# First expert's pick ahead of the round count, and a last norm by tiles with four stores

**Profiler page.** One profiled execution on the slowest core, in us unless ns is written; L12 is line 12 of the kernel. 1 busy time (PEld: TensorE's weight loads), 2 busy tenths in 40 slices (PEclk: granted clock), 3 DMA queues, 4 the chain that ended last, 5 costly groups with the idle time before them and its releaser, 6 DMA issues.

```text
span 1901.9 us, 25969 instructions
## 1 busy us (share of the span) xinstructions
PE 1812.3 (95%) x8318; PEld 1440.6 (76%) x8318; DVE 1366.9 (72%) x1702; ACT 1105.6 (58%) x1644; POOL 176.7 (9%) x208
## 2 busy tenths in 40 slices
PE   9999999989999999999999899999999999999997
PEld 6777777777888787777777677777777777777775
DVE  5644676757554675467665678888888888888897
ACT  5554454535444455545444467777777777777775
POOL 2520003101000045000200100000000000000100
PEclk9999999999999999999999899999999999999999
DMA  8555525436555467352443599999999999999994
GB/s 276 189 194 205 177 89 166 161 128 211 178 196 181 145 207 266 124 177 89 153 147 133 176 309 363 360 367 364 364 360 367 362 359 365 365 361 363 362 369 169
DMA packets 309494, 470.55 MB, mean 247 GB/s; under 512 B 15632, under 2 KB 226448, under 8 KB 309424
## 3 DMA queue, kind: packets, MB, share of 16 engines
q1 hardware_dynamic: 296560, 422.84, 65.3%
q0 software_dynamic: 12720, 46.73, 7.2%
q10 hardware_dynamic: 144, 0.07, 0.0%
HBM read 441.79 MB, written 27.79 MB: 247 GB/s over the span
## 4 chain that ended last, share of the span: by engine, by line
PE 82%; DVE 9%; ACT 4%; issue 3%; DMA 1%; POOL 1%; DVEq 0%; ACTq 0%; POOLq 0%; SPq 0%
PE ps L1787 25%; PE ps L1789 23%; PE ps L1788 23%; PE ps L1946 4%; DVE w_lo L359 3%; PE ps L1973 2%; ACT w_hi L354 2%; PE ps L1961 1%; PE ps L1997 1%; DVE hT_lo L1138 1%; DMA raw<-in_w_in_dram 1%; PE ps L1896 1%; DMA raw<-in_mem_wo_dram 1%; DVE x L1283 1%; DVE oT_lo L1693 1%
## 5 line engine op out<-in xcount | busy, mean ns | idle before, releaser
L359 DVE TENSOR_TENSOR w_lo<-raw,w_hi 128x1024 fp32r<-128x1024 f32 (+1 forms) x630 | 749.0, 1225 | 193.9 <-ACT w_hi L354 185.9
L354 ACT ACTIVATE w_hi<-raw 128x1024 fp32r<-128x1024 f32 (+1 forms) x630 | 633.9, 1047 | 241.2 <-PE ps L1789 227.0
L1787 PE MATMUL ps<-w_hi,oT_hi 128*128 128x512 f32 (+1 forms) x840 | 339.7, 404 | 15.0 <-DVE oT_lo L1693 9.8
L1789 PE MATMUL ps<-w_hi,oT_lo 128*128 128x512 f32 (+1 forms) x840 | 328.4, 391 | 0.0
L1788 PE MATMUL ps<-w_lo,oT_hi 128*128 128x512 f32 (+1 forms) x840 | 327.5, 390 | 0.0
L1787 PE MATMUL ps<-w_hi,hT_hi 128*128 128x512 f32 (+1 forms) x752 | 301.8, 401 | 18.2 <-DVE S L1370 4.6
L1789 PE MATMUL ps<-w_hi,hT_lo 128*128 128x512 f32 (+1 forms) x752 | 294.2, 391 | 0.0
L1788 PE MATMUL ps<-w_lo,hT_hi 128*128 128x512 f32 (+1 forms) x752 | 294.0, 391 | 0.0
L359 DVE TENSOR_TENSOR w_lo<-raw_late,w_hi 128x1024 fp32r<-128x1024 f32 x176 | 207.4, 1221 | 22.8 <-ACT w_hi L354 22.8
L1787 PEld LDWEIGHTS ps<-w_hi,oT_hi 128*128 128x128 f32 x840 | 158.1, 188 | 64.6 <-issue 16.2
L1787 PEld LDWEIGHTS ps<-w_hi,hT_hi 128*128 128x128 f32 x752 | 142.3, 189 | 61.8 <-issue 12.4
(11 more groups left out here) (253 smaller groups left out, 1887.4 us busy)
## 6 DMA issues: line engine op xcount, KB each, us to landing
raw<-in_moe_w_gate_dram SPq DMA_DIRECT2D x128, 512.0 KB, 5.1
raw<-in_moe_w_up_dram SPq DMA_DIRECT2D x128, 512.0 KB, 7.0
raw<-in_moe_w_down_dram SPq DMA_DIRECT2D x96, 512.0 KB, 5.7
raw_late<-in_moe_w_down_dram SPq DMA_DIRECT2D x80, 512.0 KB, 5.7
raw<-in_w_in_dram SPq DMA_DIRECT2D x72, 512.0 KB, 4.6
raw_late<-in_moe_w_gate_dram SPq DMA_DIRECT2D x48, 512.0 KB, 5.7
raw_late<-in_moe_w_up_dram SPq DMA_DIRECT2D x48, 512.0 KB, 7.4
raw<-in_mem_wkv_dram SPq DMA_DIRECT2D x32, 512.0 KB, 4.5
```

The lines of the kernel that those rows point to most:

```text
L354: nc.scalar.activation(w_hi[:, hi_slot(us), 0:w], raw_of(us), ACT.Copy).then_inc(s_hi, 1)
L359: nc.vector.tensor_tensor(w_lo[:, hi_slot(us), 0:w], raw_of(us), w_hi[:, hi_slot(us), 0:w].bitcast(f32), ALU.subtract).then_inc(s_lo, 1)
L1787: T.matmul(out, a_hi, b_hi, start=start, stop=False)
L1789: return T.matmul(out, a_lo, b_hi, start=False, stop=stop)
```

**Old kernel.**

| what | value |
| --- | --- |
| time, median of 3 | 1912.15 us |
| lowest and highest | 1908.99 and 1914.05 us |
| the profiled execution's own time | 1903.77 us |
| its span in the profile | 1901.9 us |
| mean granted TensorE clock | 0.987 of full speed |
| PE busy | 1812.3 us, 95% |
| DVE busy | 1366.9 us, 72% |
| ACT busy | 1105.6 us, 58% |
| POOL busy | 176.7 us, 9% |
| chain that ended last | PE 82%, DVE 9%, ACT 4%, issue 3%, DMA 1%, POOL 1% |
| HBM traffic over the span | 247 GB/s |

**Task.**

```
def rms_norm(x, g):
    y = x * rsqrt(mean(x * x, axis=-1) + 1e-6)
    return y * g

logits = h @ w_router + b_router
top_val, top_idx = top_k(logits, 2)
gates = scatter(softmax(top_val), top_idx)
for e in range(8):
    y = y + gates[..., e:e+1] * ((silu(h @ w_gate[e]) * (h @ w_up[e])) @ w_down[e])
x = x + rms_norm(y, ffn_post_g)          # the output
```

**Patch.** On PE, `pick_first` runs before the number of rounds is read and before the loop, and once more at the end of every round, for the next one (with one round, the pick at the end is not used). In front of the routing counts one turn-over replaces three. The scattering matmuls of expert 7 and the additions go through both halves of row tile 0 first, and then those of tile 1. DVE's marking for the next round moves from behind the additions to ahead of them. ACT's square sum of tile 0 waits for two additions, inside the loop, and that of tile 1 for all four. In the last norm DVE computes the mean between its two gain products, and POOL only the power; the addition to `x` and the stores go by half tiles, four of each.

```diff
@@ sync
             for t in range(NT):
-                sp.wait_ge(s_final, t + 1)
-                sp.dma_start(A["out"][0][P * t:P * t + P, :], x[:, t, :]).then_inc(s_out, 16)
-            sp.wait_ge(s_out, 16 * NT)
+                for h in range(2):
+                    sp.wait_ge(s_final, 2 * t + h + 1)
+                    sp.dma_start(A["out"][0][P * t:P * t + P, 512 * h:512 * h + 512],
+                                 x[:, t, 512 * h:512 * h + 512]).then_inc(s_out, 16)
+            sp.wait_ge(s_out, 32 * NT)
@@ gpsimd
-                norm(N_POST)
+                if L + 1 < DEPTH:
+                    norm(N_POST)
+                else:
+                    pool.wait_ge(s_mean, 1)
+                    nc.gpsimd.tensor_tensor(rstd[:, N_POST:N_POST + NT], ms[:, N_POST:N_POST + NT],
+                                            mhalf[:, N_POST:N_POST + NT], ALU.pow).then_inc(s_rstd, 1)
@@ scalar
                 pair(act.snap(q0 + (NE // 2 - 1)), act.snap(r * 112 + 96), True, r)
-            squares([(ACCF[:, t, :], N_POST + t) for t in range(NT)], lambda t: act.wait_ge(s_added, nr * 4 + t))
+                act.wait_ge(s_added, act.snap(r * 4 + 3))
+            squares([(ACCF[:, t, :], N_POST + t) for t in range(NT)], lambda t: act.wait_ge(s_added, nr * 4 + 1) if t else None)
@@ vector, add_scattered
-                    hf, t = n // 2, n % 2
+                    t, hf = n // 2, n % 2
@@ vector, pair
                 if last:
+                    dve.wait_ge(s_ohp, r + 1)
+                    V.tensor_scalar(RANKM, RANKM, -float(P), None, ALU.add).then_inc(s_chain2, 1)
+                    dve.wait_ge(s_chain2, r + 1)
+                    mark(0)
                     add_scattered(q, r)
@@ vector, end
                 pair(dve.snap(q0 + (NE // 2 - 1)), True, r)
-                V.tensor_scalar(RANKM, RANKM, -float(P), None, ALU.add).then_inc(s_chain2, 1)
-                dve.wait_ge(s_chain2, r + 1)
-                mark(0)
 
             dve.wait_ge(s_added, nr * 4 + 1)
             g = wait_gain()
             y = scratch.rearrange("p (t d) -> p t d", t=NT)
-            for t in range(NT):
-                ins = V.tensor_tensor(y[:, t, :], ACCF[:, t, :], gains[:, g, :], ALU.mult)
-            link(ins)
+            V.tensor_tensor(y[:, 0, :], ACCF[:, 0, :], gains[:, g, :], ALU.mult)
+            dve.wait_ge(s_ssq, c.norm + 1)
+            V.tensor_scalar(ms[:, N_POST:N_POST + NT], ssq[:, N_POST:N_POST + NT], 1.0 / D, EPS,
+                            ALU.mult, ALU.add).then_inc(s_mean, 1)
+            link(V.tensor_tensor(y[:, 1, :], ACCF[:, 1, :], gains[:, g, :], ALU.mult))
             c.norm += 1
             dve.wait_ge(s_rstd, c.norm)
-            residual(y, N_POST, s_final)
+            for t in range(NT):
+                for c0 in (0, 512):
+                    V.scalar_tensor_tensor(x[:, t, c0:c0 + 512], y[:, t, c0:c0 + 512], rstd[:, N_POST + t:N_POST + t + 1],
+                                           x[:, t, c0:c0 + 512], ALU.mult, ALU.add).then_inc(s_final, 1)
@@ tensor
-            turn_over(3)
+            turn_over(1)
             pe.wait_ge(s_tri, 32)
...
-            pe.wait_ge(s_rounds, 1)
-            nr = pe.value_load(rounds[0:1, 0:1], min_val=1, max_val=2)
...
-            def pick_first(q, r):
-
-                pe.wait_ge(s_hrow_lo, 1)
-                pe.wait_ge(s_oh, r * 2 + 1)
-                pe.wait_ge(s_y, q * 2 + 1)
-                pe.wait_ge(s_added, r * 4 + 1)
+            def pick_first(marked, y_copied, added):
+
+                pe.wait_ge(s_oh, marked)
+                pe.wait_ge(s_y, y_copied)
+                pe.wait_ge(s_added, added)
@@ tensor, end
+            pe.wait_ge(s_hrow_lo, 1)
+            pick_first(1, 1, 1)
+            pe.wait_ge(s_rounds, 1)
+            nr = pe.value_load(rounds[0:1, 0:1], min_val=1, max_val=2)
             with pe.Fori(0, nr) as r:
                 q0 = pe.snap(r * (NE // 2))
-                pick_first(q0, r)
                 expert_start(0, q0, pe.snap(q0 * 11))
...
                 pair(pe.snap(q0 + (NE // 2 - 1)), pe.snap(r * 112 + 96), True, r)
+                pick_first(pe.snap(r * 2 + 3), pe.snap(r * NE + NE + 1), pe.snap(r * 4 + 5))
```

More of the change, by code:

```diff
@@ L318, in build @@
         s_chain2 = sem("ranks_lowered")
+        s_mean = sem("last_mean_squares_ready")
         s_final = sem("result_ready")
```

**Outcome.** The edit hardly moved the run time (-0.36%).

| | before | changed |
| --- | --- | --- |
| median time | 1912.89 us | 1905.9 us |
| lowest to highest | 1907.85 to 1917.79 us | 1901.63 to 1909.98 us |
| profiled execution, its span | 1903.77, 1901.9 us | 1905.06, 1903.5 us |
| ratio, 95% interval | | 0.9964 (0.9954 to 0.9974) |

The changed kernel is 0.36% faster (0.26% to 0.46%). The medians are 7.0 us apart; the forecast was 2.7 us and a time of 1909.4 us.

A forecast was written before the change was run, and what follows sets the result against it. The prediction took PE to bound the experts between the pick and the end, so savings of 1.6 us at the pick and 1.1 us at the end summed to 2.7 us, for 1909.4 us, between 1905.5 and 1912.6 us.

The forecast's parts named there:

- the two places: Expert 0's pick and the kernel's end; PE bounds the experts between, so each counts alone and its saving reaches the end.
- The pick: At expert 0's pick: PE starts right behind the mark, the count's read moves behind the pick's issue; saves about 1.6 us.
- The clock: At the pick: the granted clock of 0.50 was expected to stay, with one turn-over as with three.
- The end: Last additions, norm and stores: sums 0.3 us earlier, mean on DVE 0.2 us, smaller last store 0.6 us; 1.1 us.
- ACT's sums: At the end: tile 0's squares start about 0.6 us earlier, tile 1's wait for the fourth addition; sums 0.3 us earlier.
- the mean's removal: Last norm: an operation leaves POOL, but the power inherits most of the first one's slowness after idleness; 0.2 us saved.
- The stores: At the end: a last store of 256 KB overlapping three others, instead of 512 KB, saves some 0.6 us.
- The sum: Whole kernel: the savings at the pick and the end add to 2.7 us, 0.14%, giving 1909.4 us.
- The range: Measured time: between 1905.5 and 1912.6 us, likeliest 1909.4 us; chance of staying within 0.3% 0.75.
- the case that the clock comes back before the pick: At expert 0's pick: the clock's return halves the pick's 7 us, for 1906 us; no chance of its own.
- The way to end slower: Expert 0: half clock longer, 2 to 4 us; unused last pick outlasts stores, 1914 us; slower by over 0.3%: 0.05.

The follow-up runs named there:

- the routing's part alone: Kernel before with one turn-over for three, the pick ahead of reading the count, and the unused pick at each round's end; last norm unchanged: 1908.11 us, ratio 0.9978.
- the end's part alone: Changed kernel with three turn-overs, the pick inside the loop behind the count's read, and no pick at the round's end put back: 1911.58 us, ratio 1.000.

**Why the prediction had the direction right and the size too small.**

**Main cause.** The largest part of the gain that the traces can place is the pick of expert 0's rows, which no longer waits for the round count: it started 0.10 us after DVE had marked the one-hot matrix instead of 1.85 us, 1.75 us of the 2.70 us saved at the two places that the change touches. The measured times sort by it. Every kernel with the pick ahead of the count was faster than the kernel before, by ratios of 0.9964 (all of the change), 0.9967 (three turn-overs kept), 0.9978 (the routing's part alone) and 0.9979 (no pick at the round's end; its interval reaches 1.0001). Those with the pick behind the count were at 1.0000 (the end's part alone), 0.9997 (only zeros added on PE at the end) and 1.0001 (nothing changed). But of the 7.0 us between the medians the traces place only some 3 us.

**The pick, forecast 1.6 us.** The step was that PE starts right behind the mark, that the read of the count hides in PE's wait for the picked rows, and that the wait is on the path. The trace gives 1.75 us: ACT's wait for the pick fell from 4.12 to 2.37 us, PE's wait for the rows stayed at 2.56 us, and the gain was still there when expert 7's first addition came, some 800 us behind the pick in both traces. This step held.

**The clock, forecast unchanged at the pick.** It was 0.50 in both. With three turn-overs kept the changed kernel took 1906.78 us, as fast as with one within its interval, and the stretch from the mark to the span's end was the same within 0.2 us.

**The end, forecast 1.1 us.** The trace gives 0.95 us. ACT's sums came 0.39 us earlier (0.3 forecast). POOL's power, now its first operation behind 93 us of idleness, took 1.63 us where it had taken 0.72 us as the second, so that the mean's removal saved 0.24 us (0.2 forecast). The stores gave the forecast 0.6 us: the span ended 2.57 us behind the addition to x instead of 3.15 us. But that addition, now in four pieces, takes 2.74 us instead of 2.48 us; this cost of 0.26 us was put at nothing, and 0.32 us of the stores' gain were left. By itself the end's part gave no time that can be told from none (ratio 1.000, 0.9989 to 1.001), though its stage was 1.0 us shorter in the trace.

**The sum, forecast 2.7 us: this step failed.** The two places gave 2.70 us in the pair of traces, and the stretch from the mark to the end was 2.97 us shorter. But the time fell by 7.0 us (5.0 to 8.8 us by the interval), more than the 0.3% within which it was forecast to stay. What failed is the step from the two places to the measured time: what they save was to reach the end, and everything outside them was put at nothing.

- The measured time exceeds the profiled span. In the kernel before it did so by 1.55 to 3.73 us, on average 2.34 us over 50 executions of the later comparisons (11 at 1.55 to 1.62, 13 at 1.81 to 1.90, 26 at 2.63 to 3.73 us); in the changed kernel by 1.53 to 1.67 us, on average 1.58 us. That is 0.76 us, and no row of the trace shows it. It comes with an edit of PE's program: the end's part alone left the excess at 2.59 us; PE's routing part alone brought it to 1.59 us, the change without the last pick had 1.58 us, and zeros on PE at the very end brought the kernel before to 1.67 us. What in PE's program sets it stays open.
- With that, 2.97 + 0.76 = 3.7 us are accounted for. Of the measured 7.0 us, 3.3 us are not, at least 1.2 us by the interval. The traces show no place for them behind the mark: there they differ as the parts of the change do, while the start of the mark, ahead of which only the number of turn-overs differs, scatters by 10 us:

| trace | mark's start | mark's start to the span's end |
| --- | --- | --- |
| kernel before | 1085.58 us | 816.32 us |
| kernel before, again | 1094.59 us | 816.61 us |
| kernel before, zeros on PE at the end | 1096.10 us | 816.60 us |
| the end's part alone | 1090.64 us | 815.46 us |
| the routing's part alone | 1092.53 us | 814.47 us |
| all of the change | 1090.15 us | 813.35 us |
| all, with three turn-overs | 1093.39 us | 813.21 us |
| all, without the last pick (its experts took 1.1 us longer) | 1096.05 us | 814.45 us |

The two traces of the kernel before had a granted clock of 0.99 and 0.98 over the first 1060 us. Over 62 executions of that kernel the span goes with the granted clock: 1910.3 to 1915.3 us in the twelve at 0.982, 1901.5 to 1905.1 us in the three at 0.987. Such scatter is as large as the gain, and the medians of that kernel in three comparisons were 1912.89, 1911.70 and 1912.58 us. The routing's part alone measured 2.1 to 6.1 us, which its traced 2 us and the shorter excess of 0.75 us fit. That the remaining 3.3 us are scatter is argued, not shown.

The Trainium skill, in "TensorE: Matmul & The Clock Gate", section "What's actually happening", says that one and the same kernel starts with a different number of matmuls at the lower clock from run to run. This case's traces show the like in the middle of a kernel: the two executions of the kernel before had a granted clock of 1.00 and 0.91 in several windows of 20 us between 400 and 860 us, and came to the mark 9.0 us apart.

**The range.** The time of 1905.9 us lies just above the low end of the range, 1905.5 us. That it lies inside is partly luck: a time near 1906 us was forecast for the case that the clock comes back before the pick and halves its 7 us, and that did not happen; the clock was 0.50 at the pick, which again took 7 us.

**The way to end slower** (the clock stays low longer into expert 0, and the unused pick outlasts the stores) did not come. The unused pick ran from 1895.04 us to 1898.8 us at full clock, 0.11 us from one matmul to the next where the first pick took 0.21 us, and ended 4.7 us before the span; the clock in expert 0 came back after six matmuls at the lower level, where the trace before had ten.

**What to carry to other kernels.**

A loop over a count that the chip computes makes everything inside it wait for the read of that count (here 1.75 us at the first pick); work of the first round that needs no count can go ahead of the loop, and the read then hides behind the next wait for another engine. Where a stage saves 1 to 3 us of 1900, compare traces from a common event on (here the mark), since the spans of two executions of the same kernel differed by 9.3 us. And an expectation for the measured time should allow for what lies outside the span.

**What the runs showed of the hardware.**

- The measured time exceeds the profiled span by an amount that differs between kernels that differ in PE's program alone: 1.55 to 3.73 us in 50 executions of the kernel before, 1.54 to 1.65 us in 11 with the pick ahead of the count, 1.62 to 1.72 us in 10 with zeros added at the end. All 42 executions of four kernels with the pick ahead of the count have 1.53 to 1.67 us.
- POOL's first operation behind some 93 us of idleness is about 0.9 to 1.1 us longer: the power took 1.63 us as the first and 0.72 us as the second operation, the mean 1.26 us as the first and 0.19 us earlier in the same kernel, 0.1 us behind another operation.
